# Eight-core diffusion backbone: inputs of the first stage laid out so that each load reads one contiguous piece

### Which function is being tuned?

```python
D_MODEL = 1024; SEQ = 512; DEPTH = 2; D_FF = 2816; N_MOD = 9

def swiglu(h, w_in, w_out):
    g, u = jnp.split(h @ w_in, 2, axis=-1)
    return (jax.nn.silu(g) * u) @ w_out
...
    silu_c = jax.nn.silu(c)
    for i in range(DEPTH):
        m = jnp.split((silu_c @ w_mod[i] + b_mod[i])[:, None, :], N_MOD, axis=-1)
        h = h + 0.5 * m[2] * swiglu(modulate(rms_norm(h), m[0], m[1]), w_ff_in[i, 0], w_ff_out[i, 0])
        a = modulate(rms_norm(h), m[3], m[4])
        # layer 0: grouped 2-D Fourier mixing; layer 1: Conformer convolution
        h = h + m[5] * y
        h = h + 0.5 * m[8] * swiglu(modulate(rms_norm(h), m[6], m[7]), w_ff_in[i, 1], w_ff_out[i, 1])
    return h
```

### What does the change do?

Five inputs get another layout in memory, and the loads name them by one index each. What lands in on-chip memory, the order of the loads and their waits stay as they are. Before, a load of x read 4 KB per partition at a distance of 16 KB, a half of the first unit 8 KB at 16 KB, a half set 4 KB at 8 KB, a head load two pieces of 4 KB per partition, 32 KB apart, at 288 KB from partition to partition, and a ring load 8 KB per partition at 288 KB. After it, each of them reads 512 KB or 1 MB in one contiguous piece.

```diff
--- before.py
+++ after.py
@@ -117,12 +117,12 @@
     return names
 
 
-def hybrid_backbone(nc, x_chunks, c, w_mod, w_mod_first, first_units, units, dft_tables, columns, out):
-    T = x_chunks.shape[2]
-    KD = x_chunks.shape[1]
+def hybrid_backbone(nc, x_pairs, c, head_pairs, ring_pairs, w_mod_first, first_halves, first_units, units, dft_tables, columns, out):
+    T = x_pairs.shape[3]
+    KD = 2 * x_pairs.shape[0]
     D = KD * P
     TC = T // P
-    NI = first_units.shape[0] // 3
+    NI = (first_units.shape[0] + 2) // 3
     NV = 9
     MU = 512
     UC = MU // P
@@ -601,7 +601,7 @@
 
                 if n >= RAW_A:
                     sp.wait_ge(*w_ready(n - RAW_A))
-                sp.dma_start(raw_a[n % RAW_A][:], first_units[n]).then_inc(s_raw[n % RAW_A], 16)
+                sp.dma_start(raw_a[n % RAW_A][:], first_units[n - 2]).then_inc(s_raw[n % RAW_A], 16)
 
             def load_blocks(pair):
 
@@ -609,17 +609,16 @@
                     sp.wait_ge(s_mod_mac, 2 * (pair + 1))
                 else:
                     sp.wait_ge(s_mod_mac, HEAD_DOTS + 2 * (pair - RING // 2 + 1))
-                layer, b = divmod(FIRST_RING + 2 * pair, NV * KD)
                 at = 2 * pair % RING
-                sp.dma_start(ring_blocks[:, at:at + 2], w_mod[layer][:, b:b + 2]).then_inc(s_mod_in[pair % (RING // 2)], 16)
+                sp.dma_start(ring_blocks[:, at:at + 2], ring_pairs[pair]).then_inc(s_mod_in[pair % (RING // 2)], 16)
 
             def first_rows(part, ch):
                 rows = slice(part * UNIT // 2, (part + 1) * UNIT // 2)
-                sp.dma_start(raw_a[ch][:, rows], first_units[ch][:, rows]).then_inc(
+                sp.dma_start(raw_a[ch][:, rows], first_halves[part, ch]).then_inc(
                     s_raw[ch] if part else s_first_in[ch], 16)
 
             def head_load(k):
-                sp.dma_start(head_blocks[k - DIRECT], w_mod[0][:, k:k + KD + 1:KD]).then_inc(s_head_in[k - DIRECT], 16)
+                sp.dma_start(head_blocks[k - DIRECT], head_pairs[k - DIRECT]).then_inc(s_head_in[k - DIRECT], 16)
 
             def load_unit(u):
                 src = dft_tables if u == 0 else units[u - 1]
@@ -644,10 +643,10 @@
                         sp.wait_ge(s_bias_row, 1)
 
             for n in range(KD // 2):
-                sp.dma_start(h[:, 2 * n:2 * n + 2], x_chunks[:, 2 * n:2 * n + 2]).then_inc(s_x_in[n], 16)
+                sp.dma_start(h[:, 2 * n:2 * n + 2], x_pairs[n]).then_inc(s_x_in[n], 16)
             for half in range(2):
                 rows = slice(4 * half, 4 * half + 4)
-                sp.dma_start(first_unit[:, rows], w_mod_first[:, rows]).then_inc(s_unit_in[half], 16)
+                sp.dma_start(first_unit[:, rows], w_mod_first[half]).then_inc(s_unit_in[half], 16)
             for ch in range(2):
                 first_rows(0, ch)
             head_load(2)
@@ -2221,15 +2220,19 @@
     return np.concatenate(parts, axis=1)
 
 
-def mod_blocks(w):
+def mod_pairs(w, direct=2, first_ring=16):
     layers, d, n = w.shape
-    return np.ascontiguousarray(w.transpose(0, 2, 1).reshape(layers, n // P, P, d).transpose(0, 2, 1, 3))
+    blocks = w.transpose(0, 2, 1).reshape(layers * n // P, P, d)
+    chunks = d // P
+    head = np.stack([np.stack([blocks[k], blocks[k + chunks]], axis=1) for k in range(direct, chunks)])
+    ring = blocks[first_ring:].reshape(-1, 2, P, d).transpose(0, 2, 1, 3)
+    return np.ascontiguousarray(head), np.ascontiguousarray(ring)
 
 
 def mod_first(w):
     d = w.shape[1]
     both = np.concatenate([w[0][:, 0:2 * P], w[0][:, d:d + 2 * P]], axis=1)
-    return np.ascontiguousarray(both.reshape(d // P, P, 4 * P).transpose(1, 0, 2))
+    return np.ascontiguousarray(both.reshape(2, d // P // 2, P, 4 * P).transpose(0, 2, 1, 3))
 
 
 def first_ff_units(w_in, w_out, n_steps, paired):
@@ -2284,11 +2287,15 @@
     inputs = {name: np.asarray(a) for name, a in inputs.items()}
     batch, seq, d = inputs["x"].shape
     n_steps = inputs["w_ff_out"].shape[2] // GATE
+    head_pairs, ring_pairs = mod_pairs(inputs["w_mod"])
+    first = first_ff_units(inputs["w_ff_in"][0, 0], inputs["w_ff_out"][0, 0], n_steps, 8)
     shared = {
         "in_c": inputs["c"],
-        "mod_blocks": mod_blocks(inputs["w_mod"]),
+        "head_pairs": head_pairs,
+        "ring_pairs": ring_pairs,
         "mod_first": mod_first(inputs["w_mod"]),
-        "first_units": first_ff_units(inputs["w_ff_in"][0, 0], inputs["w_ff_out"][0, 0], n_steps, 8),
+        "first_halves": np.ascontiguousarray(first[0:2].reshape(2, P, 2, UNIT // 2).transpose(2, 0, 1, 3)),
+        "first_units": np.ascontiguousarray(first[2:]),
         "units": weight_units(inputs, n_steps),
     }
     columns = column_table(inputs)
@@ -2296,15 +2303,15 @@
     for core in range(N_CORES):
         order = token_order(core, seq)
         own = {
-            "x_chunks": np.ascontiguousarray(inputs["x"][0][order].T.reshape(-1, P, seq).transpose(1, 0, 2)),
+            "x_pairs": np.ascontiguousarray(inputs["x"][0][order].T.reshape(-1, 2, P, seq).transpose(0, 2, 1, 3)),
             "dft_tables": dft_tables(order, d),
             "column_table": np.ascontiguousarray(np.concatenate([columns, halo_mask(core)], axis=1)),
         }
         maps.append({**shared, **own})
 
     nc = _bacc.Bacc("TRN2", target_bir_lowering=False, num_devices=N_CORES, dynamic_dma_scratch_size=512)
-    names = ["x_chunks", "in_c", "mod_blocks", "mod_first", "first_units", "units", "dft_tables",
-             "column_table"]
+    names = ["x_pairs", "in_c", "head_pairs", "ring_pairs", "mod_first", "first_halves", "first_units", "units",
+             "dft_tables", "column_table"]
     args = [nc.dram_tensor(name, maps[0][name].shape, mybir.dt.from_np(maps[0][name].dtype),
                            kind="ExternalInput").ap() for name in names]
     args.append(nc.dram_tensor("out_h", (OWN, d), F32, kind="ExternalOutput").ap())
```

### Where does the old version spend its time?

The page is one execution under the profiler, slowest core; times in us unless marked ns, Lnnn a source line. Parts: engine busy times, 40 slices in busy tenths (PEclk is TensorE's granted clock), DMA queues, the critical chain, the costliest instruction groups (busy, mean ns, idle before and its releaser), DMA issues.

```text
span 798.8 us, 9307 instructions; the slowest of 8 cores (790.3 to 798.8 us)
## 1 busy us (share of the span) xinstructions
PE 776.4 (97%) x3690; PEld 605.7 (76%) x3690; DVE 680.7 (85%) x790; ACT 401.5 (50%) x437; POOL 18.5 (2%) x25
## 2 busy tenths in 40 slices
PE   7899999899999999999999999999999999899997
PEld 5588888788888888888897676676766768758784
DVE  3886988879878988988999888888988889989995
ACT  3535313302322231321568777777777772469883
POOL 0000000000000000000330000000000000000000
PEclk9999999999999999999999999999999999999999
DMA  8999999998998997979629899999999974269992
GB/s 253 286 311 341 343 341 331 334 316 263 345 357 265 335 343 254 309 272 318 254 71 292 296 331 347 343 344 319 343 348 348 338 282 158 105 216 327 349 362 75
DMA packets 33804, 234.94 MB, mean 294 GB/s; under 512 B 3681, under 2 KB 3809, under 8 KB 6498
## 3 DMA queue, kind: packets, MB, share of 16 engines
q1 hardware_dynamic: 33616, 234.11, 86.7%
q10 hardware_dynamic: 146, 0.25, 0.1%
HBM read 234.09 MB, written 0.26 MB: 293 GB/s over the span
## 4 chain that ended last, share of the span: by engine, by line
PE 72%; DVE 13%; DMA 11%; ACT 2%; issue 1%; SPq 0%; POOL 0%; DVEq 0%; ACTq 0%
PE bank L1642 10%; PE bank L1644 10%; PE bank L1643 10%; PE bank L1994 6%; PE bank L1998 6%; PE bank L1995 6%; DMA ring_blocks<-mod_blocks 6%; DVE ring_blocks L1138 4%; PE bank L1648 4%; PE bank L1650 3%; PE bank L1649 3%; DMA raw_unit<-units 3%; DVE w_lo L1134 3%; DMA raw_a<-first_units 2%; PE bank L2031 2%; PE bank L2032 2%
## 5 line engine op out<-in xcount | busy, mean ns | idle before, releaser
L1167 DVE TENSOR_TENSOR set_lo<-raw_unit,set_hi 128x2048 fp32r<-128x2048 f32 x87 | 195.3, 2285 | 0.1
L811 ACT ACTIVATE set_hi<-raw_unit 128x2048 fp32r<-128x2048 f32 x87 | 165.1, 1912 | 27.0 <-PE bank L1650 13.9
L1138 DVE SCALAR_TENSOR_TENSOR ring_blocks<-ring_blocks,silu_b 128x1024 f32<-128x1024 f32 x136 | 161.5, 1221 | 15.4 <-DMA ring_blocks<-mod_blocks 15.2
L1642 PE MATMUL bank<-a_hi,w_hi 128*128 128x512 f32 x336 | 130.8, 389 | 0.0
L1644 PE MATMUL bank<-a_lo,w_hi 128*128 128x512 f32 x336 | 130.7, 389 | 0.0
L1643 PE MATMUL bank<-a_hi,w_lo 128*128 128x512 f32 x336 | 130.7, 389 | 0.0
L1994 PE MATMUL bank<-set_hi,x_split 128*96 128x512 f32 x208 | 82.5, 396 | 1.8 <-ACT x_split L1013 1.8
L1995 PE MATMUL bank<-set_lo,x_split 128*96 128x512 f32 x208 | 81.8, 393 | 0.0
L784 ACT ACTIVATE tmp_a<-bank 128x512 f32<-128x512 f32 x22 | 13.1, 597 | 132.4 <-PE bank L1644 132.4
L1642 PE MATMUL bank<-p_hi,w_hi 128*128 128x512 f32 (+1 forms) x192 | 72.3, 377 | 3.2 <-DVE w_lo L1134 2.5
L1134 DVE TENSOR_TENSOR w_lo<-raw_a,w_hi 128x2048 fp32r<-128x2048 f32 x31 | 71.0, 2290 | 5.0 <-ACT w_hi L763 5.0
(11 more groups left out here) (230 smaller groups left out, 1238.5 us busy)
## 6 DMA issues: line engine op xcount, KB each, us to landing
raw_unit<-units SPq DMA_DIRECT2D x90, 1024.0 KB, 11.8
ring_blocks<-mod_blocks SPq DMA_DIRECT2D x68, 1024.0 KB, 11.8
raw_a<-first_units SPq DMA_DIRECT2D x31, 1024.0 KB, 12.4
raw_unit_late<-units SPq DMA_DIRECT2D x10, 1024.0 KB, 12.2
gate_rows<-units SPq DMA_DIRECT2D x8, 1024.0 KB, 12.9
conv_memory<-units SPq DMA_DIRECT2D x7, 1024.0 KB, 12.8
h<-x_chunks SPq DMA_DIRECT2D x4, 512.0 KB, 8.2
mod_first_in_w<-mod_first SPq DMA_DIRECT2D x2, 1024.0 KB, 13.9
```

The source lines that it names most:

```text
L811: act.activation(set_of(v)[0][:], whole_of(v)[:], ACT.Copy).then_inc(s_unit_hi, 1)
L1138: dve.scalar_tensor_tensor(out=blk, in0=blk, scalar=1.0, in1=silu_b[:], op0=ALU.mult, op1=ALU.mult, accum_out=mod_dot[:, column:column + 1 ...
L1167: dve.tensor_tensor(lo[:], whole_of(v)[:], hi[:].bitcast(F32), ALU.subtract).then_inc(s_unit, 1)
L1642: pe.matmul(bank, wh, xh, start=start, stop=False, skip_group_check=True)
```

### How long did it take before?

| | |
|---|---|
| time, median of 3 runs | 800.59 us (800.52 to 817.74) |
| time of the profiled execution | 800.65 us |
| its span, slowest core | 798.8 us (cores 790.3 to 798.8) |
| TensorE busy | 776.4 us, 97% of the span, 3690 matmuls |
| VectorE busy | 680.7 us, 85% |
| ScalarE busy | 401.5 us, 50% |
| DMA packets | 33804, 234.94 MB, mean 294 GB/s |
| loads of modulation pairs | 68 of 1024 KB, median 11.8 us from issue to landing |
| loads of weight sets, stage A | 31 of 1024 KB, 12.4 us |
| loads of half sets | 4 of 512 KB, 24.3 us |
| loads of x | 4 of 512 KB, 8.2 us |

### What happened to the run time?

The edit cost 2.0% of the run time.

The changed kernel takes 816.24 us (median of 5 executions, 816.07 to 817.56); before, the median of the executions beside it is 800.59 us. The ratio is 1.0202, with a 95% interval of 1.0187 to 1.0216. The number can't be understood without the clock that each core was granted: in each of the five executions at least one pair of neighbouring cores (0 and 1, 2 and 3, 4 and 5, or 6 and 7) has a mean granted clock of 0.961 to 0.963 and ends at 811 to 816 us; of the kernel before, four of five executions took 799.79 to 801.10 us, and one (817.74 us) is as long as those of the changed kernel.

A forecast was written before the change was run, and what follows sets the result against it. The prediction took TensorE, busy nearly throughout the middle of the stage, as the bound, with only the opening open to faster loads. Sum: 800.6 - 1.4 = 799.2 us, between 797.0 and 801.1 us.

The forecast's parts named there:

- The sum: Whole kernel: 800.6 us before, less 1.4 us gained in the first part, gives 799.2 us.
- the opening: First 24.4 us (TensorE busy 20.24 us) and next 9.6 us (busy 6.52 us): the only part open to faster loads.
- The strongest way to the other side: Loads landing sooner let later ones crowd the halves and head blocks; the opening loses some 2 us, 802.6 us.
- the chance of 0.01 for slower by over 2%: Whole kernel: slower by over 2% was given 0.01, within 2% 0.98.
- The slices of 199 to 261 GB/s between 15 and 26 us: In the opening: where layout cost would show; at 338 GB/s the second half set could land up to 3.8 us sooner.
- The head blocks: Their loads go from two pieces of 4 KB per partition to one of 8 KB; no time of their own.
- The gain of 1.4 us: In the opening: all that faster loads give, with x and the first unit landing about 1 us sooner.
- the wait for the second half set: In the opening, before the modulation columns: gives only about 0.7 us unless x and the first unit land sooner.
- The idle 2.48 us of TensorE in the long stretch: From 148.5 to 354 us: mostly not waits for loads, so nothing was taken from them.

### Why was the prediction wrong?

The prediction was 799.2 us, 1.4 us less than before, between 797.0 and 801.1 us. The kernel took 816.24 us.

The main cause: pairs of neighbouring cores (0 and 1, 2 and 3, 4 and 5, or 6 and 7) are granted only 0.81 of TensorE's clock for a fifth of the run. Such a pair is called fallen here. In the profiled execution cores 6 and 7 are granted 0.81 of the clock from about 42 to about 200 us. TensorE is the limit there, so the 158 us hold 604 matmuls instead of 699, which is 21.5 us, and core 7 ends at 815.0 us where core 0, at the full clock, ends at 793.4. The pairs changed from one execution to the next, and in all five at least one fell. As the time is that of the slowest of eight cores, one pair in four is enough. By its times the kernel before had a fallen pair in one execution of five beside these (817.74 us). So the loss of 2% compares executions with a fallen pair with executions without. In a later comparison on one chip the changed kernel had it in 8 of 8 executions (22 of 32 pairs) and the kernel before in 9 of 11 (15 of 44 pairs), with medians of 818.91 and 821.47 us: there the change cost nothing. Over all later comparisons, on three chips, the kernel before had it in 25 of 34.

The contiguous loads do not bring it by themselves: a pause of TensorE at the start of its dense work keeps it away in nearly all executions. With all loads contiguous and one more pause of TensorE of 1.34 us at 34 us, only 1 of 14 executions on two chips had a fallen pair, and the others took 799 to 804 us; without the pause all 13 had one, 5 beside the result and 8 on one of these two chips. That pause is 1.34 us of idle time on every core, on some cores it brings about 3 us more by a lower clock behind it, and it gains some 18 us in the median (800.92 against 818.91 us on one chip).

That the change made the fall more frequent by taking a gap away is argued, not shown. The argument rests on TensorE's last wait for the low part of the first activations, some 30 to 38 us from the start. In eight traces without an added pause, both cores of 22 pairs wait only about 1.6 us there, at the full clock up to 34 us, and 8 of these pairs fell; in 10 pairs one core waits about 2.3 us, or is granted less than the full clock before 34 us, and none fell. In the kernel before all four pairs are of the second kind, in the changed one all four are of the first. But 9 of those 10 pairs are in traces in which no pair fell at all, so the count is weak, and the kernel before, for all its longer waits, had a fallen pair in 25 of the 34 later executions.

Two signs stood on record before the change. The first is in the times: one of the three executions of the kernel before took 817.74 us and the others 800.5 to 800.6, so something worth 17 us came and went. The second is in the trace, which shows that the clock moves, though in another way: down to about half of it, for a few microseconds, behind an idle stretch. These are the stretch of 148 to 200 us on core 7, the core that the page shows, and two short ones:

```profile
34.00:38.00 4.00, 4.00 (x12) 3.09 (x12) 3.73 (x8) 2.98 (x4) 0.00 (x0) 0.57 1.01 290
...
148.00:200.00 52.00, 49.52 (x211) 40.51 (x210) 44.75 (x61) 12.12 (x10) 0.00 (x0) 0.97 0.92 300
...
158.00:160.00 2.00, 2.00 (x6) 1.54 (x6) 2.00 (x6) 0.00 (x0) 0.00 (x0) 0.50 0.96 332
```

and after the change, on core 0:

```profile
148.00:200.00 52.00, 52.00 (x231) 43.08 (x230) 44.46 (x63) 12.74 (x11) 0.00 (x0) 1.00 0.92 307
```

Before, the clock fell to 0.50 behind a wait of TensorE of 2.48 us that ended at 156 us. Wait and clock together leave 20 matmuls fewer in the stretch, 4.5 us. It fell to 0.57 in 34 to 38 us too, behind a wait of 2.30 us. Nothing in this trace shows the level of 0.81.

The Trainium skill, in "TensorE: Matmul & The Clock Gate", Part 1, tells of a peak-current limiter that takes TensorE to 13/16 of its clock once three cores of a die run dense matmuls. By that sentence the level agrees with the 0.81 of the traces. The scope does not: there the whole die goes down and stays down while the load lasts, and here one pair does, with the other pair of its die at 0.999 and 1.000, and it comes back at about 200 us with TensorE still busy all the time. Nearest to it is one execution of the changed kernel with the added pause: 905.66 us, with all four cores of one die at 0.813 to 0.816 over the whole run. Where they differ the traces decide.

Point by point:

- The sum took TensorE as the limit of the stage and held that only the opening is open to faster loads. That TensorE is the limit was right, and it is why the loss was so large. But I took TensorE's speed as given and priced idle time alone. No term of the sum was for the clock, though a row read before had 0.95 in 34 to 70 us, and one of three times before was 17 us longer. This is the step that failed: the clock, put at nothing, measured 21.5 us on the core that sets the time. Without it the kernel would take about 795.3 us, an estimate from the 793.4 us of the slowest core at the full clock and the 1.9 us between span and time (816.93 - 815.0). That lies below the stated range, so the gain was mis-sized as well.
- The strongest way to the other side was to be that later loads crowd the half sets and head blocks, 802.6 us. It did not happen: the opening loaded faster, 281 against 249 GB/s in the first 24.4 us. The true way to the other side was not named, and so the range and the chance of 0.01 for slower by over 2% were much too sure.
- The slices of 199 to 261 GB/s between 15 and 26 us were taken to be the cost of the layout. Right: 213 to 216 GB/s on the slower core of each pair from 15 to 24 us became 319 to 340 on all.
- The head blocks were named as what changes most, from two pieces of 4 KB per partition to one of 8 KB. That is true of the diff, but the slow loads of the opening were others. With the head loads alone contiguous one core of each pair still loads at 199 to 262 GB/s there; with the half sets alone contiguous none does (299 to 331), and with them alone strided 210, 213 and 255 are back on three cores. The slow loads were the half sets: 4 KB per partition at a distance of 8 KB.
- The gain of 1.4 us was 0.7 us at the wait for the second half set and another 0.7 from x and the first unit, 1 us sooner. On core 7 neither came in full. The first modulation columns were only 0.29 us sooner (27.52 against 27.81), the matmuls of the first unit that they need started 0.48 us later (21.21 against 20.73), and the first matmul of the feed-forward started 0.38 us later. Before, and after:

```profile
29.03 0.58 PE L1712 MATMUL bank<-a_hi,w_hi 128*128 128x512 f32 x1
...
29.41 0.58 PE L1711 MATMUL bank<-a_hi,w_hi 128*128 128x512 f32 x1
```

  Yet the gain was larger than forecast, and it came later: among cores outside fallen pairs the slowest ends at 793.4 us instead of 798.8, 5.4 us sooner. I read core 7 only. Slower cores of other pairs waited for the low part of later activations as well. Core 0 before:

```profile
55.48 0.47 PE L1642 MATMUL bank<-a_hi,w_hi 128*128 128x512 f32 x1 [1.50 <-DVE a_lo L1188]
58.73 0.50 PE L1642 MATMUL bank<-a_hi,w_hi 128*128 128x512 f32 x1 [1.62 <-DVE a_lo L1188]
```

  These 3.1 us are gone after the change.
- The idle 2.48 us of TensorE in the long stretch were held to be mostly not waits for loads, and nothing was taken from them. Wrong. Before, VectorE waited 15.2 us for ring loads, the chain of waits runs from a ring load (132.1 to 148.3 us) over VectorE to TensorE at 156 us, and the wait and the lower clock behind it cost core 7 4.5 us. After the change VectorE waits 1.0 us for ring loads on core 7, whose TensorE is slower there, and 3.7 us on core 1 at the full clock.

Still open: whether and by which of the five layouts the change makes the fall more frequent, and why the kernel before had it so much more often in the later comparisons. With the head alone contiguous 2 of 16 pairs fell, beside 10 of 28 with the kernel before; with the half sets alone contiguous 9 of 32, beside 21 of 64. With all but the head contiguous 9 of 16 fell, beside 10 of 28; with all but the half sets 4 of 16, beside 21 of 64. x with the first unit, and the ring, were not tried alone. Nor is it told apart whether the pause works by the gap itself or by moving TensorE against the other engines and the neighbouring core.

### What carries over to other kernels?

Look at the spread of the times before a change: one that is 17 us longer than the others asks for a term of its own. Where TensorE is busy all the time on several cores, treat its clock as part of the sum: compare the number of matmuls per microsecond and the granted clock of every core, not the busy share of one. A change that only takes waits away can then cost more than it gives, and a short pause at the start of the dense stretch can be worth trying. Compare enough executions of both kernels to see how often each has the lower clock. Read the rates of neighbouring cores side by side, since a load that is strided by a few KB may slow only one of the two, and judge a change on the slowest core at the full clock beside the measured time.

### What did the runs show of the hardware?

- In four traces the granted clock fell to 0.81 on both cores of a pair together, between 36 and 42 us from the start, and was back at 195 to 202 us, after some 160 us, under the same load. Which pair it was changed from one execution to the next. In some executions it was much more: two pairs with a mean of 0.813 to 0.816 over a whole run, 905.66 us.
- One core of a pair loaded at 213 to 216 GB/s while its neighbour, with the same program, loaded at 302 to 316; with the changed kernel both had 319 to 340. The Trainium skill says in "HBM Reference", Specifications, that the two cores of a pair share the bandwidth of their memory. No run here shows a limit of that share: the uneven pairs moved 517 to 529 GB/s in all, and with the changed kernel a pair moved 648 to 669.
- Pauses of some 3 us at 35 us and later brought the clock to 0.76 on average over the next 28 us; a pause of 1.34 us left it at 1.00 on some cores, and brought it to about half for some microseconds on others (12 matmuls in the 4 us from 38 us on instead of 19).
